# Encoder block on one core: order of the first copies of x and of the first weights, the bank of the third unit, and VectorE's order in the last LayerNorm

### What does this kernel compute?

```python
z = h @ w_in[l]                      # (512, 1024) @ (1024, 5064): q, k, v, kv latent, indexer, gates
oa = _swa_sink_attention(...)        # sliding window, 16 heads
ob = _dsa_attention(...)             # indexer scores, top 128 keys of each query
m = sigmoid(ga) * (oa @ w_branch_a) + sigmoid(gb) * (ob @ w_branch_b)
h = LayerNorm(alpha * h + m @ w_out)
h = LayerNorm(alpha * h + moe(h))    # top group of 4, then 2 of its 8 SwiGLU experts
```

### What does the change do?

The first chunk's weights arrive in three transfers (two, two and four of its eight rows of 128) in place of two. ScalarE copies all four x tiles of the first half before any weights, then the two small weight pieces one after the other; the last piece's copy stays two tiles into the second half. TensorE waits for each piece where it first uses it. The third unit moves from bank 6 to bank 0. The low part of the second chunk is made half by GpSimd and half by VectorE. In the last LayerNorm, VectorE's order is written out: the variance and the last operation of tile 2 come ahead of the additions of tile 3, the one of tile 1 stands behind the variance of tile 2, and two semaphores replace one that both steps of the root shared.

```diff
@@ -103,6 +103,7 @@
 RING = 3
 EXS = 6
 SPLIT_BY_ROWS = range(7, 23)
+FIRST_ROWS = [slice(0, 2), slice(2, 4), slice(4, 8)]
 SPAN = 192
 IDX_PAIRS = (TT - 1) * IH // 2
 KA_COPIES = 7
@@ -129,6 +130,8 @@
         return 2 * (i % 2) + (kind == "b")
     if kind in ("qb", "gate"):
         return 6
+    if (kind, i) == ("qi", 1):
+        return 0
     return 6 + u % 2
 
 
@@ -528,9 +532,11 @@
                 half = slice(h * D // 2, (h + 1) * D // 2)
                 for t in range(TT):
                     sp.dma_start(x_nat[:, t, half], x[0, t * P:(t + 1) * P, half]).then_inc(x_landed[h][t], 16)
-                sp.dma_start(w_raw[0][:, 4 * h:4 * h + 4, :],
-                             mats[mat][0, half, c0:c0 + WCOLS].rearrange("(k p) n -> p k n", p=P)
-                             ).then_inc(w0_landed[h], 16)
+                for n, k in enumerate(FIRST_ROWS):
+                    if k.start // 4 == h:
+                        sp.dma_start(w_raw[0][:, k, :],
+                                     mats[mat][0, k.start * P:k.stop * P, c0:c0 + WCOLS].rearrange("(k p) n -> p k n", p=P)
+                                     ).then_inc(w0_landed[n], 16)
             chunk(1)
             small = [(wuk, w_uk[0]), (wuv, w_uv[0]), (kvg[:, :], kv_norm_g[0].unsqueeze(1)),
                      (rw[:, :, 0:NG], rg_w[0].rearrange("(k p) g -> p k g", p=P)),
@@ -679,7 +685,7 @@
 
             def split_first(h):
 
-                pool.wait_ge(w0_high, h + 1)
+                pool.wait_ge(w0_high, h + 2)
                 k = slice(4 * h, 4 * h + 4)
                 nc.gpsimd.tensor_tensor(w_lo[0][:, k], w_raw[0][:, k], w_hi[0][:, k].bitcast(F32), ALU.subtract
                                         ).then_inc(w_split, DT // 2)
@@ -688,6 +694,10 @@
 
                 pool.wait_ge(w_high, c)
                 raw, hi, lo = w_raw[c % RING], w_hi[c % RING].bitcast(F32), w_lo[c % RING]
+                if c == 1:
+                    k = slice(0, DT // 2)
+                    nc.gpsimd.tensor_tensor(lo[:, k], raw[:, k], hi[:, k], ALU.subtract).then_inc(w_split, DT)
+                    return
                 n = DT if c in SPLIT_BY_ROWS else 1
                 for i in range(n):
                     k = slice(i * DT // n, (i + 1) * DT // n)
@@ -849,10 +859,11 @@
                 turn_first(0, t)
                 if t % 2:
                     keep_awake(t + 1)
+            pe.wait_ge(xt_high, TT)
             pe.wait_ge(w0_high, 1)
-            pe.wait_ge(xt_high, TT)
             first_units(0, 2, w_hi[0], x_hi, first=True)
             turn_first(1, 0)
+            pe.wait_ge(w0_high, 2)
             first_units(2, 4, w_hi[0], x_hi)
             turn_first(1, 1)
             pe.wait_ge(xt_split, TT)
@@ -862,7 +873,7 @@
             turn_first(1, 3)
             pe.wait_ge(w_split, DT // 2)
             first_units(0, 4, w_lo[0], x_hi)
-            pe.wait_ge(w0_high, 2)
+            pe.wait_ge(w0_high, 3)
             pe.wait_ge(xt_high, 2 * TT)
             first_units(4, 8, w_hi[0], x_hi)
             pe.wait_ge(xt_split, 2 * TT)
@@ -898,6 +909,8 @@
                 hi, lo = w_hi[c % RING], w_lo[c % RING]
                 if k0 == 0:
                     pe.wait_ge(w_split, DT * (c + 1))
+                if c == 1 and k1 > DT // 2:
+                    pe.wait_ge(back_split, 1)
                 xh, xl = (branch_hi[kind], branch_lo[kind]) if kind in ("a", "b") else (x_hi, x_lo)
                 for k in range(k0, k1):
                     if kind in ("a", "b") and i == 0:
@@ -1309,10 +1322,10 @@
         def _(act):
             step = Steps(act, act_step)
 
-            def high_first(h):
-
-                act.wait_ge(w0_landed[h], 16)
-                k = slice(4 * h, 4 * h + 4)
+            def high_first(n):
+
+                act.wait_ge(w0_landed[n], 16)
+                k = FIRST_ROWS[n]
                 nc.scalar.activation(w_hi[0][:, k], w_raw[0][:, k], ACT.Copy).then_inc(w0_high, 1)
 
             def high(c):
@@ -1321,8 +1334,11 @@
                 nc.scalar.activation(w_hi[c % RING], w_raw[c % RING], ACT.Copy).then_inc(w_high, 1)
 
             for n in range(2 * TT):
-                if n in (2, TT + 2):
-                    high_first(n // TT)
+                if n == TT:
+                    high_first(0)
+                    high_first(1)
+                if n == TT + 2:
+                    high_first(2)
                 act.wait_ge(xt_done, n + 1)
                 h, t = n // TT, n % TT
                 nc.scalar.activation(x_hi[:, 4 * h:4 * h + 4, t * P:(t + 1) * P],
@@ -1584,6 +1600,10 @@
                 V.tensor_tensor(x_lo[:, part[0], part[1]], psum[:, n % 6, :].rearrange("p (k c) -> p k c", k=4),
                                 x_hi[:, part[0], part[1]].bitcast(F32), ALU.subtract).then_inc(xt_split, 1)
 
+            dve.wait_ge(w_high, 1)
+            back = slice(DT // 2, DT)
+            V.tensor_tensor(w_lo[1][:, back], w_raw[1][:, back], w_hi[1][:, back].bitcast(F32), ALU.subtract
+                            ).then_inc(back_split, 1)
             V.memset(rw[:, :, NG:NGP], 0.0).then_inc(pads_ready, 1)
             V.memset(rb[:, NG:NGP], TAKEN).then_inc(pads_ready, 1)
             step(V.memset(best8[:, :, :], ABSENT))
@@ -1969,40 +1989,62 @@
                 step.count = at_branch[0]
                 dve.wait_ge(ah_ready, TT)
                 dve.wait_ge(side_copied, 3)
+
+                def add(t):
+
+                    sums = psum[:, SUM_BANK[t]:SUM_BANK[t] + 2, :].rearrange("p b c -> p (b c)")
+                    dve.wait_ge(summed, t + 1)
+                    if t < TT // 2:
+                        dve.wait_ge(yk_landed[t][0], 32)
+                        step(V.scalar_tensor_tensor(rows(t), rows(t), comb[:, 0, t:t + 1], sums, ALU.mult, ALU.add))
+                    if t == 1:
+                        variance(0)
+                    dve.wait_ge(yk_landed[t][1], 32)
+                    V.scalar_tensor_tensor(rows(t), yk[t][1], comb[:, 1, t:t + 1], rows(t) if t < TT // 2 else sums,
+                                           ALU.mult, ALU.add, accum_out=ln[:, 1, 0, t:t + 1]).then_inc(r2_ready, 1)
+                    dve.wait_ge(r2_ready, t + 1)
+                    V.tensor_scalar(ln[:, 1, 1, t:t + 1], ln[:, 1, 0, t:t + 1], -1.0 / D, None, ALU.mult
+                                    ).then_inc(mean2_ready, 1)
+
+                def rows(t):
+                    return yk[t][t >= TT // 2]
+
+                def centre2(t):
+
+                    dve.wait_ge(mean2_ready, t + 1)
+                    V.scalar_tensor_tensor(centred[t], rows(t), ln[:, 1, 1, t:t + 1], ln2g, ALU.add, ALU.mult
+                                           ).then_inc(scaled2_ready, 1)
+
                 def variance(t):
+
                     dve.wait_ge(ssq2_ready, t + 1)
                     V.tensor_scalar(ln[:, 1, 5, t:t + 1], ln[:, 1, 2, t:t + 1], 1.0 / D, LN_EPS, ALU.mult, ALU.add
-                                    ).then_inc(rstd2_steps, 1)
-
-                for t in range(TT + 1):
-                    if t == TT:
-                        variance(t - 1)
-                    else:
-                        sums = psum[:, SUM_BANK[t]:SUM_BANK[t] + 2, :].rearrange("p b c -> p (b c)")
-                        rows = yk[t][t >= TT // 2]
-                        dve.wait_ge(summed, t + 1)
-                        if t < TT // 2:
-                            dve.wait_ge(yk_landed[t][0], 32)
-                            step(V.scalar_tensor_tensor(rows, rows, comb[:, 0, t:t + 1], sums, ALU.mult, ALU.add))
-                        if t:
-                            variance(t - 1)
-                        dve.wait_ge(yk_landed[t][1], 32)
-                        V.scalar_tensor_tensor(rows, yk[t][1], comb[:, 1, t:t + 1], rows if t < TT // 2 else sums,
-                                               ALU.mult, ALU.add, accum_out=ln[:, 1, 0, t:t + 1]).then_inc(r2_ready, 1)
-                        dve.wait_ge(r2_ready, t + 1)
-                        V.tensor_scalar(ln[:, 1, 1, t:t + 1], ln[:, 1, 0, t:t + 1], -1.0 / D, None, ALU.mult
-                                        ).then_inc(mean2_ready, 1)
-                        dve.wait_ge(mean2_ready, t + 1)
-                    if t < TT:
-                        V.scalar_tensor_tensor(centred[t], rows, ln[:, 1, 1, t:t + 1], ln2g, ALU.add, ALU.mult
-                                               ).then_inc(scaled2_ready, 1)
-                    if t:
-                        dve.wait_ge(scaled2_ready, t)
-                        dve.wait_ge(rstd2_steps, 2 * t)
-                        for h in range(2) if t == TT else (slice(0, D),):
-                            cols = slice(h * D // 2, (h + 1) * D // 2) if t == TT else h
-                            V.scalar_tensor_tensor(centred[t - 1][:, cols], centred[t - 1][:, cols], ln[:, 1, 4, t - 1:t],
-                                                   ln2b[:, cols], ALU.mult, ALU.add).then_inc(out_ready, 1)
```

(37 more changed lines are left out.)

### Where does the old version spend its time?

How to read it: one execution, slowest core, us unless ns; L and a number is a source line. 1 busy time by engine, 2 the same in 40 slices (tenths; PEclk the granted TensorE clock), 3 DMA queues, 4 the chain that set the end, 5 groups by cost and what they waited for, 6 DMA issues and landing times.

```text
span 764.4 us, 12099 instructions
## 1 busy us (share of the span) xinstructions
PE 735.1 (96%) x4400; PEld 512.7 (67%) x4400; DVE 377.5 (49%) x1000; ACT 303.4 (40%) x613; POOL 258.4 (34%) x310
## 2 busy tenths in 40 slices
PE   7999999999999999999999999999989999998894
PEld 6875886777777777776888878855555555554441
DVE  2246998877677766665422255646411111111146
ACT  3546325776645555567232131123422222221123
POOL 3740552222222222224786300022323333333211
PEclk8999999999999999999999999999999999999998
DMA  8330442222222222224623376599999999999973
GB/s 233 120 101 8 132 138 70 69 70 69 70 70 69 70 70 69 69 70 166 208 68 110 138 296 255 185 402 413 417 414 419 417 416 418 417 415 419 413 298 154
DMA packets 60183, 161.00 MB, mean 211 GB/s; under 512 B 8650, under 2 KB 37330, under 8 KB 48100
## 3 DMA queue, kind: packets, MB, share of 16 engines
q1 hardware_dynamic: 55092, 152.31, 52.9%
q0 software_dynamic: 5040, 8.02, 2.8%
HBM read 152.56 MB, written 16.25 MB: 221 GB/s over the span
## 4 chain that ended last, share of the span: by engine, by line
PE 85%; DMA 6%; DVE 3%; ACT 2%; issue 1%; SPq 1%; POOL 0%; DVEq 0%; POOLq 0%; ACTq 0%
PE psum L906 38%; PE psum L1211 12%; PE psum L1227 6%; PE psum L894 5%; PE psum L981 4%; DMA arena<-in_w_up_dram 4%; PE psum L1112 2%; PE psum L1039 2%; PE psum L1017 2%; PE psum L1033 2%; PE psum L837 2%; PE psum L951 1%; PE psum L1193 1%; DMA arena<-pair_rows 1%; DVE arena L1703 1%
## 5 line engine op out<-in xcount | busy, mean ns | idle before, releaser
L906 PE MATMUL psum<-arena,arena 128*128 128x512 f32 (+1 forms) x1296 | 317.0, 395 | 2.5 <-DVE arena L1703 1.3
L906 PEld LDWEIGHTS psum<-arena,arena 128*128 128x128 f32 x1296 | 235.0, 188 | 63.7 <-issue 15.5
L694 POOL TENSOR_TENSOR arena<-arena,arena 128x256 fp32r<-128x256 f32 (+1 forms) x139 | 145.5, 1082 | 236.1 <-ACT arena L1321 236.0
L1211 PE MATMUL psum<-arena,gate_a_T 128*64 128x256 f32 x1024 | 123.4, 383 | 6.3 <-DMA arena<-in_w_up_dram 6.2
L1211 PEld LDWEIGHTS psum<-arena,gate_a_T 128*64 128x64 f32 x1024 | 70.8, 137 | 54.4 <-issue 25.2
L1321 ACT ACTIVATE arena<-arena 128x2048 fp32r<-128x2048 f32 x27 | 51.5, 1907 | 36.5 <-DMA arena<-in_w_branch_b_dram 24.0
L1964 DVE COPY gate_a_T<-psum 128x128 f32<-128x128 f32 x32 | 9.3, 291 | 113.7 <-PE psum L1193 110.4
L1421 ACT ACTIVATE arena<-psum 128x1024 f32<-128x1024 f32 (+3 forms) x48 | 37.1, 773 | 69.6 <-PE psum L1017 50.4
L1411 ACT ACTIVATE arena<-arena,negm 128x193 f32<-128x193 f32 (+5 forms) x128 | 62.4, 492 | 3.6 <-DVE negm L1673 3.6
L1227 PE MATMUL psum<-arena,gate_a_T 128*64 128x512 f32 x256 | 61.9, 604 | 0.4 <-DVE gate_a_T L1964 0.4
L1527 ACT ACTIVATE gate_a_T<-psum 64x256 f32<-64x256 f32 x32 | 12.1, 377 | 116.9 <-PE psum L1211 116.9
(11 more groups left out here) (256 smaller groups left out, 882.5 us busy)
## 6 DMA issues: line engine op xcount, KB each, us to landing
arena<-in_w_down_dram SPq DMA_DIRECT2D x32, 1024.0 KB
arena<-in_w_gate_dram SPq DMA_DIRECT2D x31, 1024.0 KB
arena<-in_w_up_dram SPq DMA_DIRECT2D x31, 1024.0 KB
arena<-in_w_in_dram SPq DMA_DIRECT2D x19, 1024.0 KB, 5.4
pair_rows<-arena SPq DMA_DIRECT2D x16, 256.0 KB, 5.6
arena<-in_w_branch_a_dram SPq DMA_DIRECT2D x4, 1024.0 KB, 6.0
arena<-in_w_branch_b_dram SPq DMA_DIRECT2D x4, 1024.0 KB, 5.2
arena<-in_w_out_dram SPq DMA_DIRECT2D x4, 1024.0 KB, 8.3
```

The source lines that it names most:

```text
L694: nc.gpsimd.tensor_tensor(lo[:, k], raw[:, k], hi[:, k], ALU.subtract).then_inc(w_split, DT // n)
L906: ins = nc.tensor.matmul(ps[:, columns(kind)], wp[:, k, col:col + P], xp[:, k, columns(kind)], start=k == 0 and p == 0, stop=k == DT - 1 a ...
L1211: ins = nc.tensor.matmul(psum[CAP * g:CAP * g + CAP, 2 + s % 2, 0:FF], xgT[s % 2][:, k % 4, k // 4, :], ex_gu[slot][:, g, k, :], start=k = ...
```

### What were the times without the change?

| what | value |
| --- | --- |
| time, median of three runs | 762.3 us (761.82, 762.3, 765.36) |
| the profiled execution, its own time | 766.17 us |
| its span in the profile | 764.4 us |
| mean granted clock of TensorE | 0.991 of full speed |
| busy share: TensorE, VectorE, ScalarE, GpSimd | 96%, 49%, 40%, 34% |
| chain that ended last: TensorE, DMA, VectorE, ScalarE | 85%, 6%, 3%, 2% |

### Faster or slower?

The edit saved 0.51% of the run time.

| | before | after |
| --- | --- | --- |
| time, median of 20 runs each | 765.01 us (761.21 to 766.74) | 761.06 us (759.04 to 762.52) |
| the profiled execution: span, mean granted clock | 764.4 us, 0.991 | 758.6 us, 0.995 |
| first products start | 10.88 us | 9.81 us |
| the 32 products that end the first two units start | 18.71 us | 14.81 us |
| third unit starts | 26.55 us | 22.11 us |

The ratio is 0.9949, 95% interval 0.9939 to 0.9959: 3.95 us between the medians. The 20 runs of before have another median than the three shown with its profile, because its executions spread over some 5 us, in which about 762 and about 765 us are both common; this bears on the forecast.

A forecast was written before the change was run, and what follows sets the result against it. TensorE, then the weight stream, was taken to bound the middle, which just shifts; head and tail gains 1.6 + 2.8 + 1.0 + 1.1 = 6.5 us, about 5.3 with the clock's share about halved, gave 757.0 us, range 753.8 to 760.2.

The forecast's parts named there:

- the clock's 2.8 us: Head, 10.88 to 17.47 us: 6.6 us would be about 3.8 at full clock, 2.8 us gained, counted at about half.
- the earlier products: Head: with x copies first and only two weight rows needed, TensorE starts near 9.3 instead of 10.88, 1.6 us gained.
- the third unit's wait: Head: it waited 1.00 us for its bank; bank 0 and VectorE's half of the split together give 1.0 us.
- the tail: Last LayerNorm: tile 2's last operation, 1.28 us, moves into VectorE's waiting time; about 1.1 us gained.
- The strongest counter-case: Head: clock falls anyway, x's delayed second half holds TensorE up; bank and tail remain, 760.2 us; within 0.5% 0.29.
- everything between head and tail only shifts: Between head and tail, TensorE and later the weight stream just shift, as loads and copies wait on units TensorE finishes.

### Why the forecast of 757.0 us was too low

**Outcome and main cause.** The change makes the kernel 3.95 us faster, 765.01 to 761.06 us. The larger part, about 3.0 us by the estimate below, comes from TensorE's clock in the first 30 us. Before, TensorE stood still for 2.51 us ahead of its first products; the granted clock then was 0.50 (1.2 GHz), and four products took 1.83 us in place of 1.05. With the change it idles 0.86 us there and 0.54 us ahead of the third unit, the clock stays at 1.00, and the stretch from the first products to the long run of 32 takes 5.00 us in place of 7.83. Two edits of the kernel before that move no copy show the cause: with 14 more dummy transposes in that wait the trace had the same 5.00 us and 10 of 11 executions lay below 763.1 us, where before had 15 of 29; without the six that were there, none of 12 lay below 763.3, where 8 of 18 had. The medians moved less, by -0.2 and +0.7 us, because before's own executions are mixed: part of them end early as they are. The Trainium skill (TensorE: Matmul & The Clock Gate, "What's actually happening") says that the default clock is the lower one, that activity releases it, and that the moment of the change varies from run to run. The last of these fits this case, where one kernel took 761.2 to 766.7 us; which clock is the default no row here shows.

**The base was the failing step.** The forecast took 762.3 us, the median of three executions, and subtracted 5.3. It said that untraced executions may have kept the clock, and yet subtracted half of the clock's 2.8 us from a median that probably already was such a one: of 20 executions only 4 lie at 761.2 to 762.6 us, the others from 763.9 up, and their median is 765.01. So the base was 2.7 us too low, and the gain, 5.3 us against 3.95, was 1.35 us too large. Together these are the 4.06 us between 757.0 and 761.06, and the range ended at 760.2. From 765.01 the same gain would have given 759.7. Of the terms of the gain, the clock's full 2.8 us was right in the traces (2.83), and the other three were too large: 1.6, 1.0 and 1.1 us forecast for the earlier products, the third unit's wait and the tail, 1.07, 0.46 and 0.49 in the traces.

**How the gain splits.** An estimate, if before's earlier executions kept the clock and the later ones lost it. The 4 earlier ones of the 20 have a median of 762.06 us, which puts 765.01 - 762.06 = 2.95 us on the clock and 762.06 - 761.06 = 1.0 us on everything else. A second comparison gives less to the clock: of 18 executions of before the 7 up to 763.1 us have a median of 762.4, so 764.0 - 762.4 = 1.6 us for the clock and 762.4 - 760.5 = 1.9 us for the rest. The mean granted clock of each execution supports the assumption on one chip, where the 15 earlier executions average 0.9952 and the 14 later ones 0.9931 (0.0021 of 762 us is 1.6 us, and the groups' medians lie 1.8 us apart), and only in part on another (7 with 0.9949, 11 with 0.9939). The forecast had about 1.4 us for the clock and 3.7 (1.6 + 1.0 + 1.1) for the rest, which makes 5.1 and not the 5.3 that it used: the first too small, the second about two to four times too large.

**Earlier first products, 1.6 us forecast: not worth that by themselves.** They started 1.07 us earlier in the traces compared, and 1.3 us earlier on the average of four traces with either order of copies (10.24 to 10.88 us with the old, 8.83 to 9.81 with the new). But a wait that the forecast did not count stands behind them: the third unit needs the second chunk, which lands near 16.5 us, is copied in 1.92 us and split by GpSimd in 4.6. With the new order of copies alone the third unit started at 23.08 us, against 23.05 with the old order and the clock kept up. The time did not move (ratio 1.0000, 0.9989 to 1.0011). In the trace, of the slowest of 12 executions, the granted clock was 0.50 again after TensorE's idling of 2.48 us for the split.

**The third unit's bank and split, 1.0 us forecast, a wait 0.46 us shorter in the traces.** The forecast counted both as needed. For the split that was right: left whole to GpSimd, the unit waited for it 1.56 us in one trace (all else as in the change) and 2.48 us in another (the new order of copies alone), and with halves 0.54 and 0.65. The bank was not tested by itself. The wait shrank from 1.00 to 0.54 us only, because GpSimd's half of the split took 3.37 us beside VectorE's half, where two subtractions of the same size in the first chunk took 2.4. After 1.56 us the clock stayed up, after 2.48 it fell; that the half split guards the clock against a second fall is likely, not shown.

**The tail, 1.1 us forecast, 0.49 measured.** The forecast moved tile 2's last operation, 1.28 us, into VectorE's idle time. VectorE did start it there, but ended it 0.73 us after the sums of tile 3 were there, because GpSimd's root of tile 2 took 1.53 us in place of 0.54. That root ran beside a VectorE operation that reads two operands from SBUF, in both traces of the change and in the one without the new order of copies. In the kernel before, the root of tile 1 ran beside one that reads PSUM, and took 0.54 us; that of tile 0 ran beside one with both operands in SBUF, and took 1.54. The long roots ended 0.40 to 0.44 us after the VectorE operation beside them, and GpSimd's half of the split 2.24 us after VectorE's, as if they had waited for its end (timeline of the kernel before):

```profile
744.21 1.27 DVE L1990 SCALAR_TENSOR_TENSOR arena<-arena,comb,arena 128x1024 f32<-128x1024 f32 x1
...
744.38 1.54 POOL L801 TENSOR_TENSOR ln<-ln,half_neg 128x1 f32<-128x1 f32 x1 [13.56 <-DVE ln L1974]
...
748.70 1.27 DVE L1990 SCALAR_TENSOR_TENSOR arena<-arena,comb,psum 128x1024 f32<-128x1024 f32 x1
...
748.87 0.54 POOL L801 TENSOR_TENSOR ln<-ln,half_neg 128x1 f32<-128x1 f32 x1 [2.95 <-DVE ln L1974]
```

So this could be read before the change was made. The Trainium skill (SBUF — State Buffer, "SBUF: two separate sides") says that a VectorE operation with two SBUF inputs and a GpSimd operation that reads SBUF lock one pair of ports against each other for a whole instruction; the 1.0 us added to the root, and to GpSimd's half split, agree with that.

**The strongest counter-case, 760.2 us by a clock that falls all the same, did not happen.** The clock stayed up in both traces of the change, and its 20 executions have a mean granted clock of 0.9956. The forecast's claim that everything between head and tail only shifts held to 0.03 us as far as the first expert (4.44 us at the third unit, 4.41 there).

**Open.** Each execution has one mean granted clock on record, which also takes in the time behind TensorE's last work; how far each untraced one lost its clock in the head was not seen, and the split by groups rests on times. With the six transposes taken out, the clock column showed 1.00 while products took the 1.8 us of the lower clock, so that column alone does not settle it for any execution. The Trainium skill (TensorE: Matmul & The Clock Gate, "Seeing it yourself") warns that the trace's records of the clock are not reliable, and here they were not. The wait for the expert weights differed by up to 1.9 us between two traces of the same change (5.3 and 7.2 us); why was not looked into, and how much of the distance between the groups of before is due to such waits stays open.

### What carries over to other kernels?

Where TensorE's stalls in a start-up decide whether its clock stays up, judge each stall by its length and follow the chain past the first one: moving one wait forward can create the next, here 2.48 us, after which the clock was lower again. Take the base of a small forecast from as many executions as show its spread, and don't subtract a loss from executions that may not have had it. Ahead of placing a GpSimd step on a critical path, look at what VectorE reads at that moment.

### What was not expected of the hardware?

Idle times of 2.08 to 2.51 us ahead of products were followed by products at half the rate in four traces: of the kernel before, of the new order of copies alone, of the change without that order, and of the kernel before without its six dummy transposes. In the third of these the first four products still ran at the full rate, 1.05 us, and the next four took 1.84. Idle times of 0.49 to 1.56 us in the head were followed by the lower clock in none. One kernel's executions came to fall into groups about 2 to 3 us apart, for the most part through this if the estimate above holds. GpSimd's subtraction of 128 by 1024 took 2.38 us with no VectorE operation on two SBUF operands beside it, and 3.37 beside VectorE's of the same size.
